# The second weight chunk loaded, split and used in four slices, as the first one already is

**Profile.** How to read it: one execution, slowest core, us unless ns; L and a number is a source line. 1 busy time by engine, 2 the same in 40 slices (tenths; PEclk the granted TensorE clock), 3 DMA queues, 4 the chain that set the end, 5 groups by cost and what they waited for, 6 DMA issues and landing times.

```text
span 1179.6 us, 20683 instructions
## 1 busy us (share of the span) xinstructions
PE 1147.2 (97%) x8670; PEld 1109.1 (94%) x8670; DVE 648.8 (55%) x851; ACT 520.0 (44%) x711; POOL 103.9 (9%) x92
## 2 busy tenths in 40 slices
PE   7999999999999999999999999999999999999996
PEld 6999999889898999999999999998898989999995
DVE  5454544667766645544475454455767575554443
ACT  5334333354654543443364434335446564344332
POOL 1000000210063000000100000010103510000001
PEclk9999999999999999999999999999999999999998
DMA  8445444441433554444534544443323335444431
GB/s 335 161 161 178 143 165 159 160 145 59 138 109 109 179 178 147 173 161 161 169 124 172 175 150 164 161 168 128 128 81 134 114 105 210 151 174 157 158 114 41
DMA packets 28099, 176.95 MB, mean 150 GB/s; under 512 B 3264, under 2 KB 4352, under 8 KB 10240
## 3 DMA queue, kind: packets, MB, share of 16 engines
q1 hardware_dynamic: 26288, 170.18, 42.3%
q0 software_dynamic: 1744, 5.81, 1.4%
HBM read 171.72 MB, written 4.25 MB: 149 GB/s over the span
## 4 chain that ended last, share of the span: by engine, by line
PE 91%; DVE 5%; ACT 2%; issue 1%; DMA 1%; SPq 0%; DVEq 0%; ACTq 0%
PE ps L457 25%; PE ps L458 25%; PE ps L459 25%; PE ps L496 1%; PE ps L501 1%; PE ps L497 1%; PE ps L889 1%; PE ps L887 1%; PE ps L888 1%; ACT w_high L1056 1%; PE ps L871 1%; PE ps L876 1%; PE ps L872 1%; DMA raw<-weights 1%; DVE z L1450 1%
## 5 line engine op out<-in xcount | busy, mean ns | idle before, releaser
L457 PE MATMUL ps<-x_high,w_high 128*128 128x288 f32 x1584 | 473.2, 299 | 8.8 <-DVE x_low L1761 5.9
L1339 DVE TENSOR_TENSOR w_low<-raw,w_high 128x2048 fp32r<-128x2048 f32 (+3 forms) x152 | 332.3, 2186 | 249.9 <-ACT w_high L1056 249.8
L459 PE MATMUL ps<-x_high,w_low 128*128 128x288 f32 x1584 | 468.3, 296 | 0.0
L458 PE MATMUL ps<-x_low,w_high 128*128 128x288 f32 x1584 | 468.1, 295 | 0.0
L1056 ACT ACTIVATE w_high<-raw 128x2048 fp32r<-128x2048 f32 (+2 forms) x167 | 304.6, 1828 | 128.3 <-PE ps L459 119.0
L457 PEld LDWEIGHTS ps<-x_high,w_high 128*128 128x128 f32 x1584 | 298.8, 189 | 10.1 <-DVE x_low L1761 6.0
L458 PEld LDWEIGHTS ps<-x_low,w_high 128*128 128x128 f32 x1584 | 298.6, 189 | 0.3
L459 PEld LDWEIGHTS ps<-x_high,w_low 128*128 128x128 f32 x1584 | 298.8, 189 | 0.0
L459 PE MATMUL ps<-hid_high,w_low 128*128 128x288 f32 x704 | 208.5, 296 | 0.0
L458 PE MATMUL ps<-hid_low,w_high 128*128 128x288 f32 x704 | 208.3, 296 | 0.0
L457 PE MATMUL ps<-hid_high,w_high 128*128 128x288 f32 x704 | 207.7, 295 | 0.0
(11 more groups left out here) (289 smaller groups left out, 1026.8 us busy)
## 6 DMA issues: line engine op xcount, KB each, us to landing
raw<-weights SPq DMA_DIRECT2D x139, 1024.0 KB, 4.9
raw<-weights SPq DMA_DIRECT2D x16, 768.0 KB, 4.4
raw<-weights SPq DMA_DIRECT2D x4, 968.0 KB, 4.7
raw<-weights SPq DMA_DIRECT2D x6, 512.0 KB, 3.6
out_k<-kT POOLq DMA_DIRECT2D x2, 864.0 KB, 4.7
raw<-weights SPq DMA_DIRECT2D x2, 640.0 KB, 5.0
hT<-x_in SPq DMA_DIRECT2D x4, 288.0 KB, 5.3
out_y<-hT SPq DMA_DIRECT2D x4, 288.0 KB, 2.1
```

The source lines that it names most:

```text
L457: pe.matmul(out, wh, xh, start=first, stop=False, skip_group_check=True)
L458: pe.matmul(out, wh, xl, start=False, stop=False, skip_group_check=True)
L459: return pe.matmul(out, wl, xh, start=False, stop=last, skip_group_check=True)
L1339: dve.tensor_tensor(wl, r, wh.bitcast(F32), ALU.subtract).then_inc(low_ready, 1)
```

**Old kernel.**

| what | value |
|---|---|
| median of 3 runs | 1181.95 us (1181.73 to 1183.01) |
| profiled execution: its own time | 1181.46 us |
| its span in the profile | 1179.6 us |
| PE busy | 97% of the span |
| chain that ended last | PE 91%, DVE 5%, ACT 2%, DMA 1% |
| granted TensorE clock, mean | 0.995 |
| chunk 0, one slice on ScalarE, at 10.03 us | 0.61 us |
| table load on ScalarE, from 11.59 us | 1.28 us |
| a whole chunk on VectorE, at 15.19 us and at 17.69 us | 2.29 us each |

**Task.**

```python
def swiglu(x, w_gate, w_up, w_down):
    return (jax.nn.silu(x @ w_gate) * (x @ w_up)) @ w_down

def encoder_layer(h, mixer, ln_g, ln_b, f_gate, f_up, f_down):
    h = layer_norm(DN_ALPHA * h + 0.5 * swiglu(h, f_gate[0], f_up[0], f_down[0]), ln_g[0], ln_b[0])
    o, state = mixer(h)          # four parallel head groups, their caches and w_o
    h = layer_norm(DN_ALPHA * h + o, ln_g[1], ln_b[1])
    h = layer_norm(DN_ALPHA * h + 0.5 * swiglu(h, f_gate[1], f_up[1], f_down[1]), ln_g[2], ln_b[2])
    return h, state
```

**Modification.** The four `sp.dma_start` calls for slices of chunk 1 follow those for chunk 0 and x. ScalarE and VectorE split chunk 1 slice by slice ahead of `ffn`, so the table load at the top of `ffn` comes behind ScalarE's four slices. TensorE waits for a slice of chunk 1 where it waited for the whole. The bytes loaded and the arithmetic are the same.

```diff
+        second_landed = [sem(f"second_landed{part}") for part in range(3)]
+        second_high, second_low = sem("second_high"), sem("second_low")
...
@@ sync engine: loads
+            for pair in range(4):
+                sp.dma_start(first_part(raw[:, 1, :], pair), first_part(weights[0, 1], pair))\
+                    .then_inc(second_landed[pair] if pair < 3 else raw_landed[1], 16)
             for l in range(DEPTH):
-                local = int(l == 0)
+                local = 2 * int(l == 0)
@@ TensorE: gate_up(t, k, m)
-                    if l == i == t == 0:
+                    if l == i == 0 and t < 2:
                         if k < 6:
-                            pe.wait_ge(first_low, k // 2 + 1)
+                            pe.wait_ge((first_low, second_low)[t], k // 2 + 1)
                         else:
-                            pe.wait_ge(low_ready, 1)
+                            pe.wait_ge(low_ready, t + 1)
@@ ScalarE and VectorE: the first chunk that high_until / low_until take
-            split = [1]
+            split = [2]
@@ ScalarE, behind the slices of chunk 0 and x, ahead of ffn
+            for pair in range(4):
+                act.wait_ge(second_landed[pair] if pair < 3 else raw_landed[1], 16)
+                act.activation(first_part(w_high[:, 1, :], pair), first_part(raw[:, 1, :], pair),
+                               ACT.Copy).then_inc(second_high if pair < 3 else high_ready, 1)
@@ VectorE, behind the slices of chunk 0 and x, ahead of ffn
+            for pair in range(4):
+                if pair < 3:
+                    dve.wait_ge(second_high, pair + 1)
+                else:
+                    dve.wait_ge(high_ready, 2)
+                dve.tensor_tensor(first_part(w_low[:, 1, :], pair), first_part(raw[:, 1, :], pair),
+                                  first_part(w_high[:, 1, :], pair).bitcast(F32),
+                                  ALU.subtract).then_inc(second_low if pair < 3 else low_ready, 1)
```

**Predicted.** The prediction took TensorE to bound the kernel: 3.10 us of pause plus 1.40 us of low clock give 4.5 us, less 0.1 us for a tie at chunk 2. It forecast 1177.5 us, 8 times in 10 between 1176.6 and 1179.2.

**Effect.** Change in run time: -0.41%.

| | before | after |
|---|---|---|
| median of 6 runs | 1181.80 us (1181.73 to 1183.01) | 1177.26 us (1176.85 to 1177.44) |
| span of the profiled execution | 1179.6 us | 1175.6 us |
| start of the first matmul on chunk 1 | 17.54 us | 15.06 us |
| start of the first matmul on chunk 2 | 25.37 us | 21.43 us |

The ratio after to before is 0.9959, with a 95% interval of 0.9946 to 0.9972; it goes by the means of the runs. By the medians it is 4.5 us less. The profiled execution of after is one of its slower ones (1177.44 us) and shows 4.0 us.

The account below looks back on a forecast made before the run.

Parts of the forecast that it names:

- landing times: Chunk 1's four DMA slices: the first lands near 11.5 us, the four filling the time up to about 13.3 us.
- The pause costs twice: TensorE before chunk 1: the 3.10 us pause goes, and with it the low clock behind it, 1.40 us over 13 matmuls.
- When a slice is ready: Chunk 1's split: first slice ready near 13 us, ahead of 14.44; last near 15, wanted at about 19.
- The table load "leaves the path": ScalarE's table load leaves the path too, as TensorE needs the first Silu only much later; no separate size given.
- Chunk 2 as the next gate, a tie: TensorE at chunk 2: wanted at 20.8 us, landed near 16.4 (0.7 later), split near 20.7; 0.1 us taken off.
- The way to end without a gain: Chunk 2 some 2 us later still: pause moved by one chunk, 1.4 us of clock given back, about 1181.5 us.
- Everything behind moves rigidly: After chunk 1, TensorE stays the limit and everything moves earlier rigidly, carrying the 4.5 us.

**Why the prediction of the time was right, and which of its steps were not.**

The prediction was 1177.5 us, between 1176.6 and 1179.2; measured were 1177.26 us, against 1181.80 us before. The two large terms of its sum, the pause and the half clock behind it, were right in cause and size. Its landing times and its word on the table load were not, and cost nothing here.

**The main cause.** Before the change TensorE stood still for 2.94 us between chunk 0 and chunk 1 (3.10 us later than its own pace), because ScalarE had to round the whole megabyte (1.92 us) and VectorE then to subtract the whole (2.29 us) after it had landed at 13.24 us; the 13 matmuls behind the pause then ran at a granted clock of 0.51. Split in four, a slice takes 0.63 and 0.69 us. That the splitting does it, and not the loading, is shown from both sides: with chunk 1 loaded by one DMA and split in slices the kernel took 1177.41 us, as the change's 1177.26; with it loaded in four pieces and split whole it took 1182.73 us beside 1182.20 of the kernel before.

**The pause costs twice: right, in cause and size.** The prediction took 3.10 us for the pause and 1.40 us for 13 matmuls at half the clock. With the pause left in place and filled with 21 matmuls that nobody reads, the kernel took 1180.21 us instead of 1181.76 us, 1.55 us less by the medians and 1.9 us by the means; in its trace the granted clock behind the pause was 1.00 instead of 0.51, and chunk 1 took 6.49 us instead of 7.83. The remaining 4.54 - 1.55 = 2.99 us are the pause. The 1.4 us are those of the profiled execution: without the filling single executions took from 1180.04 to 1183.03 us, with it from 1179.82 to 1180.53. The Trainium skill's page "TensorE: Matmul & The Clock Gate", section "HAM oscillation — how this bites in real kernels", describes waits between groups of matmuls that leave the next group at half the clock. By that rule shortening a pause can be worth more than the time taken off it, and the traces agree: granted clock 0.51 behind the 2.94 us pause, 1.00 behind pauses of 0.63 and 0.96 us.

**When a slice is ready: late by half a microsecond to one, without effect.** Forecast were near 13 us for the first slice and near 15 for the last; measured were 13.6 and 15.8. The step that missed is the landing, which it put near 11.5 us for the first piece and 13.3 us for the last. With TensorE waiting for all four slices and all else as in the change, ScalarE was done with x at 11.5 us and waited for the first piece until 12.06. In the change itself ScalarE was busy with x until 12.23 us and began its last slice at 14.42; GpSimd, whose first DMA waits for the last piece, issued it at 14.69 us, against 13.52 before. There was 1.5 us of room for the first slice.

**The table load "leaves the path": wrong, it never lay on it.** The prediction counted it among what the change takes out of TensorE's way. Before the change it ended at 12.87 us, ahead of the landing at 13.24. With the load put back ahead of the four slices the kernel took 1177.25 us, as the change's 1177.26. The page "ScalarE: Activation LUTs" of the Trainium skill, section "What ACT_TABLE_LOAD costs", gives 1283 ns for the load, which agrees with the 1.28 us here, and another 1380 ns of drain, which this trace does not show: the load began at 11.65 us and the next instruction at 12.95. By the page's sum, as an estimate, the first slice would have been 1.4 us later and TensorE would have waited about a microsecond; the measurement decides.

**Chunk 2 as the next gate, a tie: right in size, its cause misplaced.** Forecast were a release by its DMA near 16.4 us, readiness near 20.7 us and need at 20.8, and 0.1 us taken off for the tie. Measured in the trace after were 16.91, 21.14 and 21.43 us: both sides later, and 0.29 us of slack. In the three executions with chunk 1 in pieces, split in slices, chunk 2 released ScalarE at 16.27, 16.74 and 16.91 us, and at 16.35 us where it was split whole, against 15.75 and 15.84 us in the two with one DMA where ScalarE was waiting for it. That is 0.8 us for the pieces, near the forecast 0.7 us, and it stayed off the path by that slack alone. The forecast took the 0.7 us from pieces moving at 339 GB/s instead of 431, and yet left the end of chunk 1 at 13.3 us. In the trace after 404 GB/s moved from 10.28 to 14.60 us, and the delay was there before chunk 2: ScalarE's last slice of chunk 1 began at 14.42 us and chunk 2 released it 2.5 us later, as before the change (13.24 and 15.75 us). Why chunk 1 is whole later when it comes in pieces stays open.

**The way to end without a gain did not come, and its sum was off.** It was that chunk 2 comes some 2 us later still, with the pause and the half clock moved on by one chunk, for about 1181.5 us. By the prediction's own terms that is 1.9 us of waiting and 1.4 us of clock on top of 1181.95 - 4.5 = 1177.45 us, so about 1180.8.

**Everything behind moves rigidly: right.** Chunk 2 starts 3.94 us earlier, and a step on the residual near the end of the kernel 4.01 us earlier, in the profiled executions. That these show 4.0 us and the medians 4.5 us fits with the start: chunk 0's last matmul began at 14.93 us in the one after and 14.31 in the one before, with the same instructions. In the kernel with the table load put back it began at 14.51 us, 0.42 us earlier than after, and that execution took 1177.00 us, 0.44 us less than the profiled 1177.44.

**What the slices' own wait is worth.** With all else as in the change, but TensorE waiting for all four slices, the kernel took 1178.20 us: 0.94 us of the 4.5. One of its six executions took 1179.99 us, the others 1178.69 us or less; whether the clock fell in that one stays open.

**What to carry to other kernels.**

Where an engine waits on a chain of several steps over a whole buffer, try slices in the steps first and in the transfer second: here slicing the two splitting passes gave all of the 4.5 us and slicing the DMA none, and the sliced DMA made the next chunk about 0.8 us later. Count a pause of TensorE with the half clock that can follow it (1.4 us on a 2.94 us pause in the profiled execution, nothing on pauses of 0.63 and 0.96 us); where the pause was left in place, matmuls on idle data in it gave back 1.55 us. When a pause goes, work out when the next chunk is wanted at the engine's own pace: here it was ready 0.29 us before.

**What was not expected of the hardware.**

- The clock can fall after the pause and not in it. With chunk 1 loaded in pieces and split whole, TensorE paused for 4.20 us, ran seven matmuls at full pace and only then, from 19.12 us, fell to 0.24 us apart, for about 13 matmuls; the mean granted clock was 0.76 in the window that holds the fall (17.54 to 20.70 us). Chunk 1 took 8.00 us there and 7.83 us behind the 2.94 us pause, where the clock was low from the first, so the cost was about the same.
- The same start differs from one execution to the next. The last matmul of chunk 0 began between 13.73 and 14.93 us in the profiled executions of seven kernels, though TensorE does the same work up to there (13.73 us with chunk 1 in four pieces, 14.93 us also with four). TensorE begins at the slow pace of 0.24 us in all of them and changes to 0.13 us at different times: the last matmul at the slow pace began at 8.69 us in one and at 10.97 us in another. The profile gives a granted clock of 1.00 in that stretch, so that the slow pace is the half clock is likely by its size but not shown. A gain of under a microsecond there should not be read from one trace.
